# Half of the normed input's tiles moved 32 bytes further into their rows

**Profile.** The page is one execution under the profiler, slowest core; times in us unless marked ns, Lnnn a source line. Parts: engine busy times, 40 slices in busy tenths (PEclk is TensorE's granted clock), DMA queues, the critical chain, the costliest instruction groups (busy, mean ns, idle before and its releaser), DMA issues.

```text
span 2901.5 us, 62065 instructions
## 1 busy us (share of the span) xinstructions
PE 2777.6 (96%) x24636; PEld 2694.8 (93%) x24636; DVE 2288.7 (79%) x3726; ACT 1499.5 (52%) x2555; POOL 450.0 (16%) x487
## 2 busy tenths in 40 slices
PE   5999989999999998999999999999999999999998
PEld 5999878999999998789999998899987999999998
DVE  7998766679978786666898988888877889777654
ACT  3435655564454475554545446544776644544642
POOL 0015012010110210200104011202046101102102
PEclk9999999999999999999999999999999999999999
DMA  8996403459968652135797884488421589676353
GB/s 337 350 360 207 153 17 117 137 181 337 365 229 289 232 177 81 60 111 188 272 350 256 317 322 156 157 329 328 162 95 59 189 304 344 216 274 211 137 183 130
DMA packets 173162, 632.28 MB, mean 218 GB/s; under 512 B 19216, under 2 KB 19600, under 8 KB 172560
## 3 DMA queue, kind: packets, MB, share of 16 engines
q1 hardware_dynamic: 124128, 450.82, 43.9%
q10 hardware_dynamic: 48816, 178.41, 17.4%
HBM read 628.10 MB, written 1.05 MB: 217 GB/s over the span
## 4 chain that ended last, share of the span: by engine, by line
PE 82%; DVE 9%; ACT 5%; issue 2%; DMA 1%; POOL 0%; ACTq 0%; DVEq 0%; SPq 0%; POOLq 0%
PE psum L608 24%; PE psum L609 24%; PE psum L610 23%; DVE w_lo L578 3%; DVE qkv L1449 1%; ACT w_hi L566 1%; DVE xl L2731 1%; DMA raw<-stream_dram 1%; PE psum L2829 1%; PE psum L2849 1%; PE psum L1830 1%; ACT h_hi L1105 1%; PE psum L2843 1%; ACT sm L2326 1%; PE psum L624 1%
## 5 line engine op out<-in xcount | busy, mean ns | idle before, releaser
L608 PE MATMUL psum<-h_hi,w_hi 128*128 128x256 f32 (+1 forms) x4464 | 1258.4, 282 | 4.8 <-DVE w_lo L578 1.9
L609 PE MATMUL psum<-h_hi,w_lo 128*128 128x256 f32 (+1 forms) x4464 | 1250.8, 280 | 0.0
L610 PE MATMUL psum<-h_lo,w_hi 128*128 128x256 f32 (+1 forms) x4464 | 1248.7, 280 | 0.0
L578 DVE TENSOR_TENSOR w_lo<-raw,w_hi 128x1024 fp32r<-128x1024 f32 x852 | 1071.8, 1262 | 158.3 <-ACT w_hi L566 157.2
L566 ACT ACTIVATE w_hi<-raw 128x1024 fp32r<-128x1024 f32 x852 | 877.3, 1055 | 371.9 <-DMA raw<-stream_dram 177.2
L608 PEld LDWEIGHTS psum<-h_hi,w_hi 128*128 128x128 f32 x4464 | 842.6, 189 | 14.3 <-DVE h_lo L1205 6.1
L609 PEld LDWEIGHTS psum<-h_hi,w_lo 128*128 128x128 f32 x4464 | 841.5, 189 | 0.8 <-issue 0.7
L610 PEld LDWEIGHTS psum<-h_lo,w_hi 128*128 128x128 f32 x4464 | 840.3, 188 | 0.0
L608 PE MATMUL psum<-u_hi,w_hi 128*128 128x256 f32 x1584 | 443.0, 280 | 2.4 <-ACT length L1162 2.4
L609 PE MATMUL psum<-u_hi,w_lo 128*128 128x256 f32 x1584 | 443.4, 280 | 0.0
L610 PE MATMUL psum<-u_lo,w_hi 128*128 128x256 f32 x1584 | 442.4, 279 | 0.0
(11 more groups left out here) (456 smaller groups left out, 3561.8 us busy)
## 6 DMA issues: line engine op xcount, KB each, us to landing
raw<-stream_dram SPq DMA_DIRECT2D x852, 512.0 KB, 4.2
ada_w<-ada_dram ACTq DMA_DIRECT2D x328, 512.0 KB, 5.5
tmp<-c_dram ACTq DMA_DIRECT2D x8, 512.0 KB, 4.3
x<-x_dram SPq DMA_DIRECT2D x1, 1024.0 KB, 10.4
ctx_x<-ctx_dram ACTq DMA_DIRECT2D x1, 1024.0 KB, 4.8
means<-means_dram ACTq DMA_DIRECT2D x1, 1024.0 KB, 6.8
out_dram<-tmp SPq DMA_DIRECT2D x4, 256.0 KB, 2.5
const<-const_dram SPq DMA_DIRECT2D x1, 785.0 KB, 13.4
```

Source lines behind the costliest of these rows:

```text
L578: p.nc.vector.tensor_tensor(p.w_lo[:, slot].rearrange("p k m -> p (k m)"), p.raw[:, slot], p.w_hi[:, slot].rearrange("p k m -> p (k m)").b ...
L608: mm(out, p.w_hi[:, slot, k], hi, start=start, stop=False, skip_group_check=skip)
L609: mm(out, p.w_lo[:, slot, k], hi, start=False, stop=False, skip_group_check=skip)
L610: return mm(out, p.w_hi[:, slot, k], lo, start=False, stop=stop, skip_group_check=skip)
```

**Old kernel.**

| What | Value |
|---|---|
| median of three runs | 2904.61 us |
| the profiled execution's own time | 2903.26 us |
| its span | 2901.5 us |
| TensorE (PE) busy | 2777.6 us, 96% |
| VectorE (DVE) busy | 2288.7 us, 79% |
| ScalarE (ACT) busy | 1499.5 us, 52% |
| GpSimd (POOL) busy | 450.0 us, 16% |
| mean granted TensorE clock | 0.984 |
| share of PE in the chain that ended last | 82% |

**Computes.**

```python
def modulate(x, gain, shift, scale):
    return rms_norm(x, gain) * (1.0 + scale[:, None]) + shift[:, None]

def swiglu(h, w1, w3, w2):
    return (jax.nn.silu(h @ w1) * (h @ w3)) @ w2
...
    h = modulate(x, norm_ffn1[l], sh1, sc1)
    x = x + 0.5 * (1.0 + g1)[:, None] * swiglu(h, ffn1_w1[l], ffn1_w3[l], ffn1_w2[l])
    h = modulate(x, norm_mix[l], sh2, sc2)
    y = token_mix(h, cos, sin, w_in[l], ...)
```

**Change tried.** Tiles 4 to 7 of h_hi and of h_lo begin eight elements (32 bytes) later in their rows, at element 384 k + 8. A small class picks the tile and adds the lead, at width 256 or, where the shift columns are read too, 260. Every writer and reader of these tiles follows. The two instructions that write the shift columns of all eight tiles become two each, for tiles 0 to 3 and 4 to 7. The semaphore counts, the number of matmuls and their sizes are the same.

```diff
+LEAD = 8
+FIRST_LED = 4
...
+class Tiles:
+
+
+    def __init__(self, rows, width):
+        self.rows, self.width = rows, width
+
+    def __getitem__(self, at):
+        lead = LEAD if at[1] >= FIRST_LED else 0
+        return self.rows[at[0], at[1], lead : lead + self.width]
...
-        self.h_hi = self.fold_hi[:, :, 0:T]
-        self.h_lo = self.fold_lo[:, :, 0:T]
+        self.h_hi = Tiles(self.fold_hi, T)
+        self.h_lo = Tiles(self.fold_lo, T)
+        self.folded_hi = Tiles(self.fold_hi, TW)
+        self.folded_lo = Tiles(self.fold_lo, TW)
...
-        v.tensor_scalar(p.fold_hi[:, :, T:TW], shift, 1.0, None, ALU.mult).then_inc(p.sem["mod_prep"], 1)
+        plain, led = slice(0, FIRST_LED), slice(FIRST_LED, KD)
+        near, far = slice(T, TW), slice(LEAD + T, LEAD + TW)
+        v.tensor_scalar(p.fold_hi[:, plain, near], shift[:, plain], 1.0, None, ALU.mult)
+        v.tensor_scalar(p.fold_hi[:, led, far], shift[:, led], 1.0, None, ALU.mult).then_inc(p.sem["mod_prep"], 1)
         dve.wait_ge(p.sem["mod_prep"], prep + st.n_vec + 1)
-        v.tensor_tensor(p.fold_lo[:, :, T:TW], shift, p.fold_hi[:, :, T:TW].bitcast(F32), ALU.subtract).then_inc(
+        v.tensor_tensor(p.fold_lo[:, plain, near], shift[:, plain], p.fold_hi[:, plain, near].bitcast(F32), ALU.subtract)
+        v.tensor_tensor(p.fold_lo[:, led, far], shift[:, led], p.fold_hi[:, led, far].bitcast(F32), ALU.subtract).then_inc(
             p.sem["mod_prep"], 1)
...
+    hi, lo = (p.folded_hi, p.folded_lo) if width == TW else (p.h_hi, p.h_lo)
...
-            ins = three_pass(p, out, (s + b) % SLOTS, k, p.fold_hi[:, k, 0:width], p.fold_lo[:, k, 0:width],
+            ins = three_pass(p, out, (s + b) % SLOTS, k, hi[:, k], lo[:, k],
```

**Predicted.** TensorE, busy 96% of the span, was taken to bound the kernel where the change acts. The sum was 2904.6 + 0 + 1, less a few us for the three runs' uneven spread: 2900 us, between 2860 and 2932 us.

**After the run.** Slower: a run takes 0.64% more time than it did.

The changed kernel took 2919.88 us, the median of five runs (2917.59 to 2922.88), and the kernel before 2904.61 us, now of five runs too (2884.21 to 2907.83). Time after over time before is 1.0064, with a 95% interval of 1.0038 to 1.0089: slower by 11 to 26 us. (The ratio is taken over all runs; that of the two medians is 1.0053, 15 us.) The profiled execution took 2918.61 us, with a span of 2916.8 us and a mean granted clock of 0.986 (0.984 before).

What follows compares the result with a forecast made beforehand.

Steps and rivals of the forecast that it cites:

- the term of the moved tiles: Matmuls on tiles 4 to 7 of h, 6696 reading a moved tile: the 32-byte offset likeliest costs nothing, 0 us.
- The rival for slower: Matmuls on moved tiles: each off-boundary read costs 4.4 ns, 29 us in all, giving 2934 us; chance 0.21 for slower by over 1%.
- The rival for faster: Matmuls on h: breaking fixed tile spacing brings the fast pace, 29 to 59 us less; chance 0.29 for faster by over 1%.
- The split writes: Shift-column writes on VectorE: at most 2.6 us added there if halves last as long as wholes, 0 to 1 us on the path.

**Why the prediction was wrong in its direction, and what slows the kernel.**

**The main cause.** Moving half of the h tiles by 32 bytes changed the distance in memory between them, the moving operand, and the weights, which TensorE loads anew for every matmul, and with it the pace of the matmuls. The steady distance in time between the starts of two matmuls on h went from 117.8 to 118.9 ns: 117.8 on the four tiles left in place, 120.0 on the four moved. The proof that it is the place relative to the weights: with all eight h tiles 64 bytes further in, the kernel took 24 us more (ratio 1.0080, with 118.7 to 120.0 ns on h). With all buffers moved by 64 bytes, h lay at exactly those addresses, the weights 64 bytes elsewhere, and the kernel kept its time (0.9987, 0.9969 to 1.0006) at 117.8 ns. With all buffers moved by 32 bytes it kept it too (0.9997, 0.9973 to 1.0021), though h lay where it had cost 31 us with all eight tiles 32 bytes further in. And with the weights moved by 64 bytes but h and the second moving operand, u, by 128, it took 26 us more (1.0080, 1.0054 to 1.0106). No other engine is needed for it, none that writes the weight buffers either, which leaves TensorE's own two reads: with all eight tiles 32 bytes further in, the pace on h is 120.0 ns also where VectorE, ScalarE and GpSimd rest, and also where no DMA packet is on its way.

**What it adds.** Some 13200 steady matmuls on h at 1.1 ns more are 14.5 us. The second part is as large in the profiles: the kernel before runs some stages at 113.3 ns per matmul, not 117.8, on h and on u alike. In its profile about 3200 matmuls stand in whole groups at that pace, which is worth 3200 x 4.5 ns = 14 us; in the profile of the changed kernel there are none. The two together are close to the 29.5 us by which the distances under 150 ns on h and u grew. In that pair of profiles the distances of 260 ns and more, mostly waits, were 14.9 us less and gave half of it back; whether a slower TensorE waits less for its suppliers was not tried. In part it may be chance: the profile of the kernel before had 93.3 us at half the clock, the changed kernel's 85.3. The profile with all buffers moved by 64 bytes, at 117.8 ns and with almost no fast stretch, took 2905.46 us, and the changed kernel's took 13.2 us more: the first part alone. The one with all buffers moved by 32 bytes, with nearly as many fast matmuls as the kernel before, took 11.9 us less: the second part. That the change cost 15 us in the median and not the sum of both fits executions of the kernel before in which the fast stretches were few, but each kernel has one profile, so this is not shown.

**The step that failed.** The prediction took the term of the moved tiles as zero, because no row tied the pace to the place of a tile. It had seen the two paces in full, 852 and 885 matmuls in 100 us at the full clock, and had rightly read that a tile's place cannot explain why the kernel before switches between them. But from "the place does not choose the pace in this kernel" it went to "the place does not matter". All h and u tiles of the kernel before lie at the same distance from the weights, to 256 bytes, so its trace could not show what another distance does; the absence of a row was no evidence for zero. It forecast 5 us less than the 2904.6 us of before, and 15 us more came. In place of zero the runs showed 2.2 ns more for each matmul on a moved tile, 14.7 us, and no stretch at 113.3 ns in the changed kernel, which in the profiles is worth 12 to 14 us more.

**The rival for slower was right that a moved row costs, and twice too large in price.** It had the read of a moved row cost the 4.4 ns between the two paces on 6696 matmuls, 29 us. Measured was 120.0 - 117.8 = 2.2 ns per moved matmul, 14.7 us. It also named the wrong reason, a row that begins off a boundary. All rows of h begin on a multiple of 64 bytes in the kernel before; with everything 32 bytes later every row begins off it and costs nothing, and with all eight tiles 64 bytes further in every row begins on it and the kernel is 24 us slower.

**The rival for faster was wrong.** It supposed that the even spacing of the tiles held the slow pace and that breaking it would bring the fast one. The opposite was seen: 113.3 ns was found in the kernel before, in the one with the lead set to 0 and in the one with everything 32 bytes later, and for a short while in the one with everything 64 bytes later, and in no profile of a kernel that moved half of the h tiles, all of them by 64 bytes, or the weights against h and u. With all eight tiles 32 bytes further in it was found only on u, whose distance to the weights was the old one. The times agree in the main: the kernels in which h shows the fast pace spread over 15 to 30 us from run to run, the others over 1.4 to 5 us and, where both the lead and the h buffers were moved, over 10; but the latter have only 4 to 7 runs each.

**The split writes** were sized about right: 2.6 us was the bound on VectorE, 2.2 us was measured, and on the path nothing: with the lead at 0 and the split writes kept the ratio was 1.0010 (0.9990 to 1.0030).

**What the size of the effect hides.** The time forecast, 2900 us, was 20 us low. The time of 2919.9 us lay inside the range of 2860 to 2932, and 0.6% slower is within the 1% to which the prediction gave its largest chance, 0.50. But that was the chance of no effect, and the change has one; the rest of the chances leaned to faster, 0.29 against 0.21. That the miss is small comes of the price of a place, 2.2 ns on half of the matmuls, and of the fast stretches filling only some of the stages, and the prediction had neither term.

**Two reads at once.** The Trainium skill's page "TensorE: Matmul & The Clock Gate", in "Step-by-step: what each phase is for", has TensorE with two independent read ports for the moving and the stationary operand, so that loading the next weights does not take read bandwidth from the running matmul. Read as it stands, that gives no reason for the distance between the two buffers to matter, and the measurement decides against it for this kernel: 117.8 against 118.7 to 120.0 ns with h at the same addresses and the weights 64 bytes elsewhere. The Trainium skill's page "SBUF — State Buffer", in "Operand start alignment", says that what it gives is a rule of legality and not of speed; on speed the runs here show that 32 bytes more for every buffer cost nothing (ratio 0.9997).

**What stays open.** Only three distances between h or u and the weights were tried: 64 bytes (before), 96 (tiles 32 bytes further in) and 128 (tiles 64 bytes further in; with the weights 64 bytes and h 128 bytes later it is 128 too), each plus a multiple of 256. So whether the pattern repeats every 128 or every 256 bytes, and whether a distance exists that holds 113.3 ns throughout, was not tried. That the two reads meet in the same part of the memory is a guess; no run shows the memory's inside. Why a stage falls into the fast pace is open as well; the distance of 64 allows it and does not force it. Why a 64-byte lead on half of the tiles costs only 0 to 0.3 ns in the mean, when on all of them it costs 0.9 to 2.2 ns, is open too, as is what the read of one displaced buffer costs: with only the low part's tiles moved, 0.3 ns in the mean and 13 us in the time.

**What to carry to other kernels.**

When TensorE streams without a pause and loads weights for every matmul, where the moving buffer lies relative to the stationary one, to 32 bytes, is a parameter of its own: here a poor place cost up to 1.2% of the kernel, with no instruction changed in kind, and a buffer of 32 bytes put between the two shifts it. Look at the distance between the starts of successive matmuls, place by place in the unit, not at their durations, which moved by 0 to 2 ns here. And where all of a kernel's operands share one placement, its trace says nothing of another: give such a change a real chance on both sides.

**What the runs showed of the hardware that was not expected.**

- Matmuls of 128x256 with a weight load each run in a locked rhythm at the full granted clock: 113.3 or 117.8 ns at one distance between the operands, 118.7 or 120.0 at others where all tiles share it, for whole stages at a time. With all h tiles 32 bytes further in the rhythm repeats every six matmuls, 125 116 123 119 120 117 in the stage at 815 us and nearly so in the others.
- The slower pace does not need any other engine: with all h tiles 32 bytes further in it is 120.0 ns in 120 stretches of six matmuls with VectorE, ScalarE and GpSimd at rest and in 290 without a DMA packet. With the weights 64 bytes and u 128 bytes later it is 118.6 ns on u in 25 stretches with all of these at rest, where 26 such stretches of the kernel before have 117.8.
- With all distances kept, one and the same stage ran at 117.8 ns in the profile of the kernel before and at 113.3 ns with everything 32 bytes later: 852 and 885 matmuls in the 100 us from 2340 us on. That different executions of one program differ in this too, and spread over 24 us for it, is likely but was not seen, since each kernel has one profile.
